# Output projections of both layers from high and low parts in fp32r

**Profiler page.** The page is one execution under the profiler, slowest core; times in us unless marked ns, Lnnn a source line. Parts: engine busy times, 40 slices in busy tenths (PEclk is TensorE's granted clock), DMA queues, the critical chain, the costliest instruction groups (busy, mean ns, idle before and its releaser), DMA issues.

```text
span 1367.0 us, 16373 instructions
## 1 busy us (share of the span) xinstructions
PE 1289.7 (94%) x6333; PEld 1012.2 (74%) x6334; DVE 986.0 (72%) x1004; ACT 688.3 (50%) x633; POOL 251.5 (18%) x259
## 2 busy tenths in 40 slices
PE   7999999988999999998999999998899999999897
PEld 5885446877788787877778884687678887887676
DVE  3799663147988888885746999514798888997564
ACT  4001551144688777772740002514477877876364
POOL 2230454001123322210001001020112332220000
PEclk9999999999999999999999999999899999999997
DMA  9878273066899999985460303023489999997301
GB/s 340 307 274 337 93 264 108 1 229 228 285 372 369 315 368 374 371 328 196 152 246 1 123 2 123 1 69 125 167 290 394 387 308 384 390 372 291 143 1 62
DMA packets 121716, 314.09 MB, mean 230 GB/s; under 512 B 9036, under 2 KB 9696, under 8 KB 119584
## 3 DMA queue, kind: packets, MB, share of 16 engines
q1 hardware_dynamic: 105806, 251.94, 50.9%
q0 software_dynamic: 13616, 56.54, 11.3%
q10 hardware_dynamic: 2234, 4.75, 1.0%
HBM read 304.20 MB, written 26.70 MB: 242 GB/s over the span
## 4 chain that ended last, share of the span: by engine, by line
PE 69%; DVE 15%; DMA 7%; ACT 4%; issue 3%; SPq 1%; POOL 0%; DVEq 0%; ACTq 0%
PE ps L1940 19%; PE ps L2242 10%; PE ps L2244 9%; PE ps L2243 9%; DMA ring<-in_w_gate_e 7%; PE ps L1895 4%; DVE arena L1825 3%; PE ps L2395 2%; PE ps L2040 2%; PE ps L2396 2%; PE ps L2397 2%; DVE ring L1364 2%; PE ps L1903 1%; DVE ring_parts L1646 1%; DVE arena L1371 1%
## 5 line engine op out<-in xcount | busy, mean ns | idle before, releaser
L2243 PE MATMUL ps<-ring_parts,arena_parts 128*128 128x512 f32 x768 | 301.3, 392 | 0.0
L1940 PE MATMUL ps<-xnT,ring 128*128 128x260 f32 x1280 | 284.1, 383 | 3.6 <-DVE arena L1356 1.6
L1940 PEld LDWEIGHTS ps<-xnT,ring 128*128 128x128 f32 x1280 | 242.6, 190 | 43.0 <-issue 2.7
L1646 DVE TENSOR_TENSOR ring_parts<-ring,arena_parts 128x2048 fp32r<-128x2048 f32 x96 | 218.8, 2289 | 34.6 <-ACT arena_parts L1101 33.4
L1646 DVE TENSOR_TENSOR ring_parts<-ring,xnT_parts 128x2048 fp32r<-128x2048 f32 x96 | 218.3, 2289 | 33.3 <-ACT xnT_parts L1101 32.3
L1101 ACT ACTIVATE xnT_parts<-ring 128x2048 fp32r<-128x2048 f32 x96 | 182.2, 1916 | 75.2 <-PE ps L2244 50.7
L1101 ACT ACTIVATE arena_parts<-ring 128x2048 fp32r<-128x2048 f32 x96 | 182.0, 1914 | 75.7 <-PE ps L2244 39.2
L2243 PEld LDWEIGHTS ps<-ring_parts,arena_parts 128*128 128x128 f32 x768 | 145.4, 189 | 29.2
L2242 PE MATMUL ps<-arena_parts 128*128 128x512 f32 x384 | 155.3, 404 | 11.6 <-issue 4.3
L2242 PE MATMUL ps<-xnT_parts,arena_parts 128*128 128x512 f32 x384 | 152.9, 398 | 6.6 <-DVE arena_parts L1650 4.1
L2244 PE MATMUL ps<-arena_parts 128*128 128x512 f32 x384 | 152.1, 396 | 0.0
(11 more groups left out here) (333 smaller groups left out, 1663.6 us busy)
## 6 DMA issues: line engine op xcount, KB each, us to landing
ring<-in_w_gate_e SPq DMA_DIRECT2D x32, 2048.0 KB, 19.2
ring<-in_w_up_e SPq DMA_DIRECT2D x32, 2048.0 KB, 20.1
ring<-in_w_down_e SPq DMA_DIRECT2D x32, 2048.0 KB, 19.7
ring<-in_w_ple_gate SPq DMA_DIRECT2D x4, 2048.0 KB, 8.1
ring<-y_rows SPq DMA_DIRECT2D x16, 512.0 KB, 7.2
ring<-in_w_in_c SPq DMA_DIRECT2D x4, 2048.0 KB, 9.4
ring<-in_w_in_ab SPq DMA_DIRECT2D x3, 2048.0 KB, 45.5
x_rows<-arena ACTq DMA_DIRECT2D x10, 416.0 KB
```

What stands on the lines that cost most here:

```text
L1646: v.tensor_tensor(w_lo, w, high[hu0 % 4].bitcast(F32), ALU.subtract).then_inc(s_lo, 1)
L1940: ins = mm(s[:, half, 0:HALF], w[:, k, :], x[:, half * HALF:(half + 1) * HALF], start=(k == 0), stop=(k == n - 1))
L2243: mm(ps[:, bank, :], x, w_lo, start=False, stop=False)
```

**Timings so far.**

| What | Before |
|---|---|
| Median of 3 runs | 1368.92 us |
| The profiled execution's span | 1367.0 us |
| TensorE busy | 1289.7 us (94%) |
| VectorE busy | 986.0 us (72%) |
| ScalarE busy | 688.3 us (50%) |
| TensorE share of the chain that ended last | 69% |
| Granted TensorE clock, 229 to 286 us and 881 to 937 us | 1.00 |

**Computes.**

```python
# layer 0: attention (512 channels) and pooling (512 channels), one output projection
o_pool = einsum(pooled, w_pool) * pool_scale
mix = concatenate([o_sb, o_pool], axis=-1) @ w_out_ab
# layer 1: convolution module
y = silu(layernorm(conv(up, w_dw) + b_dw, ln_g, ln_b))
mix = y @ w_out_c
# both layers
h = h + mix
h = h + hier_moe(rmsnorm(h))       # 16 experts
h = h + sigmoid(rmsnorm(h) @ w_pg + b) * (p @ w_ple)
```

**Modification.** Weights and inputs of both output projections are split into a high part, rounded to fp32r by a ScalarE copy, and a low part, the VectorE difference, and every product becomes three fp32r products. The high parts of the weights lie in two more ring units for each layer (`ohi`, `chi`), so the slots of the early units are renumbered; the low parts replace the weights in place. In layer 0 the input chunks are taken in the order 4, 5, 6, 0, 1, 2, 3, 7. In layer 1 the first four output chunks are computed together, input chunk by input chunk, and `crow` and `csrow` stand ahead of `mean` and `var`. The core of the diff:

```diff
-    units += [("w_out_ab", c) for c in range(2)]
+    units += [("w_out_ab", c) for c in range(2)] + [("ohi", i) for i in range(2)]
...
+            units += [("chi", i) for i in range(2)]
...
-SLOT[0:22] = (0, 1, 2, 3) + (4, 5, 0, 4, 5, 0, 4, 5) + (1, 2, 3, 0, 4, 5, 1, 2) + (3, 0)
+SLOT[0:24] = (3, 4, 1, 2) + (0, 5, 3, 0, 5, 3, 0, 5) + (4, 1, 2, 3, 0, 5, 4, 1) + (2, 3) + (5, 4)
...
-    order += [("mean", 0, "act"), ("var", 0, "act"), ("crow", 0, "act"), ("csrow", 0, "act")]
+    order += [("crow", 0, "act"), ("csrow", 0, "act"), ("mean", 0, "act"), ("var", 0, "act")]
...
# ScalarE, layer 0
+            def pooled_high(m):
+                act.wait_ge(s_filled, JOBS[("poolproj", m)][0] + 1)
...
+                nc.scalar.activation(two(pooled_hi(m)), halves(ps[:, 0:2, :]), ACT.Copy,
+                                     scale=prm[:, P_SC + m:P_SC + m + 1]).then_inc(s_phi, 1)
+            def mixed_high(m):
...
+                nc.scalar.activation(mixed_hi(m), w_view(n)[:, :, (m % 4) * P:(m % 4 + 1) * P], ACT.Copy
+                                     ).then_inc(s_whigh, 1)
...
+            pooled_high(2)
+            act.wait_ge(s_cf, SBH)
+            act.wait_ge(s_ot, 3)
+            nc.scalar.activation(ahi[:, 0:3, 0:TP], xnT[:, 0:3, 0:TP], ACT.Copy).then_inc(s_mhi, 1)
+            mixed_high(2)
+            mixed_high(3)
+            act.wait_ge(s_pv, SBH)
+            nc.scalar.activation(ahi[:, 3, 0:TP], ps[:, 6, :], ACT.Copy).then_inc(s_mhi, 1)
+            act.wait_ge(s_turned, TS)
+            for odd in range(2):
...
+                ins = nc.scalar.activation(ahi[rows, :, TP:T], own, ACT.Copy)
+            ins.then_inc(s_mhi, 1)
+            pooled_high(3)
...
# ScalarE, layer 1
                 for m in range(KT):
                     act.wait_ge(s_drained["dve"], JOBS[("cg", m)][2])
                     nc.scalar.activation(csig[:, m % 2, :], csig[:, m % 2, :], ACT.Sigmoid).then_inc(s_csig, 1)
+                    if m >= 5:
+                        output_high(m - 5)
+                output_high(3)
...
                 folded(KT - 1)
+                copy_out("crow", 0, two(c_row), lambda s: s[0:CHIST, :, :])
+                copy_out("csrow", 0, two(cs_row), lambda s: s[0:TS, :, :])
...
                     nc.scalar.activation(xnT[:, k, :], acc[:, k, :], ACT.Silu, bias=prm[:, LN_B + k:LN_B + k + 1],
                                          scale=prm[:, LN_G + k:LN_G + k + 1]).then_inc(s_silu, 1)
-                copy_out("crow", 0, two(c_row), lambda s: s[0:CHIST, :, :])
-                copy_out("csrow", 0, two(cs_row), lambda s: s[0:TS, :, :])
+                    act.wait_ge(s_silu, k + 1)
+                    if not k:
+                        act.wait_ge(s_out, 16 * n_out[0])
+                    nc.scalar.activation(swished_hi[k], xnT[:, k, :], ACT.Copy).then_inc(s_mhi, 1)
...
# VectorE, layer 0
+            def mixed_low(m):
...
+                v.tensor_tensor(parts_of(n)[:, :, cols], w_view(n)[:, :, cols], mixed_hi(m).bitcast(F32), ALU.subtract
+                                ).then_inc(s_wlow, 1)
...
                     pool_projection(1)
+                    mixed_low(1)
...
+                else:
+                    dve.wait_ge(s_mhi, 1)
+                    v.tensor_tensor(xnT_r[:, 0:3, 0:TP], xnT[:, 0:3, 0:TP], ahi[:, 0:3, 0:TP].bitcast(F32), ALU.subtract
+                                    ).then_inc(s_ot, 1)
                 attend_out(p)
                 if p == 2:
                     pool_projection(0)
+                    mixed_low(0)
...
             for m in range(KT):
+                if m < 5:
+                    mixed_low(m + 3)
                 add_to_h("wout", m, m)
...
# VectorE, layer 1
+                output_low(0)
+                output_low(1)
                 dve.wait_ge(s_drained["act"], JOBS[("var", 0)][2])
                 for k in range(KT):
                     v.tensor_tensor(acc[:, k, :], acc[:, k, :], rstd[:], ALU.mult).then_inc(s_lnx, 1)
+                    if k >= 3:
+                        swished_low(k - 3)
+                for k in range(KT - 3, KT):
+                    swished_low(k)
+                output_low(2)
+                output_low(3)
...
# TensorE, layer 0
+            def part_products(s, w_hi, w_lo, x_hi, x_lo, start, stop):
+
+                for n, (w, x) in enumerate(((w_hi, x_hi), (w_hi, x_lo), (w_lo, x_hi))):
+                    for half in range(2):
+                        ins = mm(s[:, half, 0:HALF], w, x[:, half * HALF:(half + 1) * HALF],
+                                 start=start and not n, stop=stop and n == 2)
+                return ins
+
+            for m in range(KT):
+                s = fill_wait(pe, "wout", m)
+                pe.wait_ge(s_wlow, m + 1)
+                hi, lo = mixed_hi(m), parts_of(UNIT[("w_out_ab", m // 4)])[:, :, (m % 4) * P:(m % 4 + 1) * P]
+                for n, k in enumerate((4, 5, 6, 0, 1, 2, 3, 7)):
...
+                    if not m and k == 0:
+                        pe.wait_ge(s_ot, 5)
+                        pe.wait_ge(s_own, 1)
+                    if not m and k == 7:
+                        pe.wait_ge(s_drained["dve"], JOBS[("poolproj", 3)][2])
+                    x_hi, x_lo = (ahi[:, k, :], xnT_r[:, k, :]) if k < 4 else (pooled_hi(k - 4), pooled_lo[:, k - 4, :])
+                    ins = part_products(s, hi[:, k, :], lo[:, k, :], x_hi, x_lo, n == 0, n == KT - 1)
+                filled(ins)
...
# TensorE, layer 1
-                for c in range(2):
-                    n = UNIT[("w_out_c", c)]
-                    unit_wait(pe, n)
+                four = [fill_wait(pe, "woutc", m) for m in range(4)]
+                keep_busy(four[0][:, 0, 0:256], 10)
+                pe.wait_ge(s_wlow, KT + 2)
+                for k in range(KT):
+                    pe.wait_ge(s_ylo, k + 1)
                     for m in range(4):
-                        channels("woutc", 4 * c + m, w_view(n)[:, :, m * P:(m + 1) * P], KT, busy=0 if c + m else 5,
-                                 wait=lambda k: pe.wait_ge(s_silu, k + 1))
+                        ins = part_products(four[m], *output_parts(m, k), swished_hi[k], xnT_r[:, k, :],
+                                            k == 0, k == KT - 1)
+                        if k == KT - 1:
+                            filled(ins)
+                pe.wait_ge(s_wlow, KT + 4)
+                for m in range(4, KT):
+                    s = fill_wait(pe, "woutc", m)
+                    for k in range(KT):
+                        ins = part_products(s, *output_parts(m, k), swished_hi[k], xnT_r[:, k, :], k == 0, k == KT - 1)
+                    filled(ins)
```

More of the change, by code:

```diff
@@ L84, in is_rows @@
 def is_rows(u):
-    return u[0] in ("y", "gparts", "glow")
+    return u[0] in ("y", "gparts", "glow", "ohi", "chi")
 def landed_count(n):
@@ L271, in decoder_step, with pooled_hi, mixed_hi @@
         pooled = shaped(arena[:, spans:spans + 4 * T], (4, T))
+        pooled_lo = shaped(arena_r[:, spans:spans + 4 * T], (4, T))
+        ahi = shaped(arena_r[:, 11264:11264 + 4 * T], (4, T))
+        ohi = [slots[SLOT[UNIT[("ohi", i)]]][1] for i in range(2)]
+        def pooled_hi(m):
+            at = 2048 + T * (m % 3)
+            return ohi[m // 3][:, at:at + T]
+        def mixed_hi(m):
+            at = D * (m % 2)
+            return ohi[m % 4 // 2][:, at:at + D].rearrange("p (k c) -> p k c", k=KT)
         def logits_of(h):
@@ L359, in decoder_step @@
         cprod = ar(TS * CW)
+        swished_hi = [arena_r[:, at:at + T] for at in [10480 + T * k for k in range(5)] + [7360 + T * k for k in range(3)]]
         flat_x = xnT[:].rearrange("p k t -> p (k t)")
@@ L415, in decoder_step @@
         ov = [{k: sem(f"s_ov{layer}_{k}") for k in
-               ("land", "eused", "spdone", "idx", "xg", "xtf", "xt", "guf", "sil", "hid", "htf", "ht", "df", "y", "ys")}
+               ("land", "eused", "idx", "xg", "xtf", "xt", "guf", "sil", "hid", "htf", "ht", "df", "y", "ys")}
               for layer in range(2)]
@@ L426, in decoder_step @@
         s_accsum = sem("s_accsum")
+        s_spdone = sem("s_spdone")
+        s_whigh, s_wlow, s_phi, s_mhi, s_ylo = sem("s_whigh"), sem("s_wlow"), sem("s_phi"), sem("s_mhi"), sem("s_ylo")
         s_yt = sem("s_yt")
@@ L499, in used_wait @@
                         "glow": lambda layer: ("pgate", (layer, KT - 1)),
+                        "ohi": lambda i: ("wout", KT - 1), "chi": lambda i: ("woutc", 4 * i + 3),
                         "gparts": lambda layer, i: ("pgate", (layer, 5 + 2 * i))}[u[0]](*u[1:])
@@ L522, in gate_low, with parts_of @@
             return slots[SLOT[UNIT[("glow", layer)]]][1][:].rearrange("p (k c) -> p k c", k=KT)
+        def parts_of(n):
+            return slots[SLOT[n]][1][:].rearrange("p (k c) -> p k c", k=KT)
         def ple_view(n):
@@ L619, in _ @@
                             sp.wait_ge(ov[layer]["eused"], n + 2)
-                            sp.sem_inc(ov[layer]["spdone"], 1)
```

(124 more changed lines are left out.)

**After the run.** New time over old: 0.9882, so faster.

| What | Before | After |
|---|---|---|
| Median | 1368.64 us (5 runs, 1367.38 to 1371.56) | 1351.64 us (5 runs, 1349.20 to 1362.05) |
| Span of the profiled execution | 1367.0 us | 1348.4 us |
| TensorE busy | 1289.7 us | 1267.9 us |
| VectorE busy | 986.0 us | 1012.1 us |
| ScalarE busy | 688.3 us | 714.2 us |

The 95% interval of the ratio 0.9882 is 0.9848 to 0.9915: the kernel is faster by about 16 us, with 11.6 to 20.8 us inside the interval. Each of the two elementwise engines has 26 us more to do, and TensorE 22 us less.

What follows compares the result with a forecast made beforehand. TensorE was taken to bound both projections: 9.6 us saved in each, 19.2 us in two layers, less 4 us given back, leaves 15 us. Forecast 1354 us, 8 times in 10 between 1347.5 and 1363; faster by over 0.2% with 0.88.

Steps and rivals of the forecast that it cites:

- The time of a matmul: Both output projections: an fp32r matmul of 260 columns takes about 0.12 us, 384 of them 46.5 us, 9.6 us less each.
- the two terms of the prediction: Time of an fp32r matmul: about 0.43 ns for a column, and perhaps 10 ns more for the start.
- The other side: Both projections: fp32r weight load not hidden behind 260 columns, 0.15 us a matmul, 57.6 us each, kernel about 1376 us; slower 0.08.
- What was to be given back: Exposed split work in layer 0, later projection start and state rows in layer 1: together 4 us off the gain.
- the first term: Layer 0: VectorE work added around the last heads and low parts of the attention's output, about 1.5 us exposed.
- the two terms of layer 1: Layer 1: products start about 1.7 us later, and state rows copied ahead of the mean add about 1 us.
- Layer 0, 1.5 us: Layer 0: VectorE work around the last heads and low parts of the attention's output delays TensorE about 1.5 us.
- The later start in layer 1, 1.7 us: Layer 1 projection: first low part behind four multiplications, and ten warm-up calls for five, start products about 1.7 us later.
- The state rows ahead of the mean, 1 us: Layer 1: rows for the state outputs, copied ahead of the mean, add about 1 us.
- the prediction's 15: Whole kernel: net gain of 15 us, from 19.2 us in two layers less 4 us given back.

**Why the prediction was right, and where a step of it missed.**

**The main cause.** An output projection of 1024 x 1024 by 520 columns was 128 fp32 calls, each of two records of 219 ns, 56.2 us; it is now 384 fp32r matmuls of 120 ns, 46.1 to 46.2 us. TensorE was busy without a gap in both forms, in both layers, so the 10.0 us come off the kernel twice. With the projection of layer 0 changed alone the kernel took 1359.74 us against 1368.83 us, and of its stages only that projection was shorter by more than 0.2 us, 46.18 us. With one of the three products left out and all splits kept, each projection took 30.6 to 30.7 us, still 120 ns for a matmul, and the kernel 1321.51 us, 30 us less: the splits did not hold TensorE up, and at 260 columns the time of a projection follows its number of matmuls.

**The time of a matmul.** The prediction took 0.121 us, from the 0.22 to 0.23 us between starts of 512 columns and 10 ns for the start; measured were 0.120 us. 512 columns at 227 ns and 260 at 120 ns make 0.42 ns for a column and about 10 ns on top, the two terms of the prediction. The plain fp32 call needed 438 ns for the same 260 columns. The Trainium skill, in "FP8 and Floating Point Precision", section "TensorE Precision Notes", has true fp32 as four passes of high and low parts; by that rule three products should be three quarters of the streaming, and the traces agree: 3 x 120 = 360 ns against 438 ns, a ratio of 0.82 and not 0.75, with the 10 ns on top of each of three matmuls making the difference of 30 ns.

**The other side.** The prediction named a weight load that is not hidden, at 0.15 us a matmul, as the strongest way to a slower kernel, and set it aside since ten fp32r products of 80 columns had taken 1.31 us. That was right, but with less room than it reads, since that row alone gives 131 ns for one, the first product's whole passage included, and could not tell a floor of 0.13 us from one of 0.11. With every matmul of the two projections cut to 130 columns the pace was 112 ns, and each projection took 85.7 us, 80 us more for the kernel. Half the columns took 0.93 of the time, so at 130 columns something else sets the pace, and 260 columns at 120 ns stood 8 ns above it. That it is the weight load or the issue is argued; the run does not tell them apart. In "TensorE: Matmul & The Clock Gate", section "LDWEIGHTS (loading the stationary operand)", the Trainium skill puts a weight load at its columns divided by 1.2, which for 128 columns is an estimate of 107 ns. The pace of 112 ns agrees with it; the record of one weight load lasts 190 to 192 ns in that trace, as the loads overlap.

**What was to be given back.** The prediction took 4 us off: 1.5 in layer 0, 1.7 for the later start of the projection of layer 1, 1 for the transposes and copies of the convolution state, moved ahead of the mean. The total was too large, since the first term was wrong; the two terms of layer 1 missed in opposite ways, 2.7 us together where 2.4 were measured.

- Layer 0, 1.5 us: this step failed. The splits at the last heads of attention cost nothing. The splits there start at 211.25 us or later in the trace after. From the attention products that start at 186.51 us before and 188.47 us after to the first product of the projection it was 43.00 us before (to 229.51) and 42.81 us after (to 231.28), and from the last values products it was 4.17 us before (225.34 to 229.51) and 3.98 us after (227.30 to 231.28). The timeline after shows why:

```profile
213.04 1.21 DVE L1568 TENSOR_TENSOR ring_parts<-ring,ring_parts 128x1024 fp32r<-128x1024 f32 x1
...
215.60 1.49 DVE L1551 TENSOR_TENSOR xnT<-xnT,ps 128x1280 f32<-128x1280 f32 x1 [1.35 <-PE ps L2216]
...
219.77 1.22 DVE L1568 TENSOR_TENSOR ring_parts<-ring,ring_parts 128x1024 fp32r<-128x1024 f32 x1
...
221.80 1.49 DVE L1551 TENSOR_TENSOR xnT<-xnT,ps 128x1280 f32<-128x1280 f32 x1 [0.82 <-PE ps L2216]
...
228.04 1.75 DVE L1616 TENSOR_TENSOR xnT_parts<-xnT,arena_parts 128x1536 fp32r<-128x1536 f32 x1
...
230.51 1.12 PE L2263 MATMUL ps<-arena,wpool 128*128 128x260 f32 x4
...
231.28 0.59 PE L2300 MATMUL ps<-ring_parts 128*128 128x260 f32 x2
```

  The low parts of the weights (L1568) end 1.35 and 0.82 us before VectorE's next link of the chain (L1551) can start, as that waits for TensorE. The low part of three chunks (L1616) runs beside the last values products, and the projection begins with three pool chunks, which were ready.
- The later start in layer 1, 1.7 us: measured 1.98 us, from the first square sum to the first product 12.03 us before (869.09 to 881.12) and 14.01 us after (860.49 to 874.50). With ten warm-ups it is they that end last: the first low part was ready at 873.34 us. With five in place of ten the end of the projection came 0.8 us sooner, and then the first low part was what TensorE waited for. So the two causes that the prediction named act as a maximum: waiting for the low part alone would cost 1.2 us, and the warm-ups run 0.8 us beyond it.
- The state rows ahead of the mean, 1 us: measured 0.4 us. From the end of the input projection to the mean it was 46.17 us before (818.80 to 864.97) and 46.85 us after (809.79 to 856.64), 0.68 us more, and from the mean to the first square sum 4.12 and 3.85 us, 0.27 us less; the chain counts the mean's four products from a wait before (1.14 us) and from the end of warm-ups after (0.88 us), so only the sum means something. VectorE's last sum for the mean ended 46.1 us behind the input projection in both (at 864.87 and 855.86 us). Before, TensorE took it up 0.10 us later; after, it still had transposes and warm-ups to finish and took it up 0.62 us later.

So 20.0 us gained less 2.4 us given back are 17.6 us that the change explains, 2.6 us more than the prediction's 15: 0.8 us from the two projections, 1.6 us from what was to be given back, and the rest from rounding. The medians differ by 17.0 us. The two profiled executions differ by 18.6 us; the other 1 us lies in stages where nothing of the change is at work or where it cost nothing. In two stretches of them a fall of the granted clock from 1.00 or 0.94 to 0.50 moved 1.6 us one way and 1.0 us the other; the remaining 1.5 us were not traced to a cause.

**What to carry to other kernels.**

A plain fp32 matmul stretch on TensorE's critical path is worth splitting in three fp32r products if the splits fit beside matmuls, but the gain is 18% of the stretch at 260 columns, and with products of 130 columns, where a matmul still took 112 ns, the kernel was 63 us slower than with plain fp32 at 260: keep the moving side wide. The widest measured here, 512 columns, took 227 ns. Before charging for work that is added to an engine beside the critical chain, look at what that engine waits for next: if it stands idle there until another engine is done, the added work fits into the gap for nothing. Where the consumer of new data starts with a fixed run of warm-ups, count those and the data's readiness as one maximum, not as a sum.

**What the runs showed of the hardware.**

- At a granted clock of 1.00 an fp32r matmul takes 12 to 14 ns more than one cycle a column at 2.4 GHz would, at 260 columns (120 ns) as at 512 (227 ns), where a record of plain fp32 at 260 columns takes 219 ns, 2.5 ns over two cycles a column. Whether the surplus of fp32r is the weight load standing partly in the way was not tried.
- An fp32r matmul of 130 columns takes 112 ns, hardly less than one of 260.
- A plain fp32 call leaves two records, each with a weight load of its own, of 219 ns at 260 columns. If its floor is that of fp32r, 112 ns, the load is well hidden there; that was not tried.
